# Several key blocks in one PSUM tile per softmax step of a neighbourhood attention on eight Trainium2 cores

### What does this kernel compute?

```python
GRID_W = 64; NA_ROWS = 8; NA_COLS = 16; NA_HEADS = 4; HEAD_DIM = 128; PAST_LEN = 512; DEC_SEQ = 1024

def natten_latent(q, k, v, kc, vc, rpb):
    ...
    row_idx = np.clip(r - wr // 2, 0, rows - wr)[:, None] + np.arange(wr)
    ...
    s_loc = jnp.einsum('brcqhd,brckhd->bhrcqk', qb, k_blk) * scale + bias
    s_ctx = jnp.einsum('brcqhd,blhd->bhrcql', qb, kc) * scale
    p = jax.nn.softmax(jnp.concatenate([s_loc, s_ctx], axis=-1), axis=-1)
    o = (jnp.einsum('bhrcqk,brckhd->brcqhd', p[..., :n_loc], v_blk)
         + jnp.einsum('bhrcql,blhd->brcqhd', p[..., n_loc:], vc))
```

### Which lines change?

A step may now hold a list of key blocks and a list of value blocks. The `G` blocks of a step write their scores side by side into one PSUM bank (`G*n` columns), one bias operation and one exponential treat them all, and the value and row-sum matmuls are then issued block by block as before. A query row with an even first key row makes one step of 4 blocks; one with an odd first row makes three steps, of 1, 3 and 1 blocks. The bias of a group is a strided view of the bias table. Other attention calls keep one block for each step.

```diff
         def emitS(st):
             kT, kR, q, qR, n, off, bias, bR, v, vR = st
-            if n <= 170:
-                ps_ap, ps_b = K.pslot()
-            else:
-                ps = K.psum()
-                ps_ap, ps_b = ps.ap, ps.b
-            mm(ps_ap[:, :n], kT, q, True, True, kR + qR, [ps_b], True)
+            kTs = kT if isinstance(kT, list) else [kT]
+            G = len(kTs)
+            ps = K.psum()
+            ps_ap, ps_b = ps.ap, ps.b
+            for j in range(G):
+                mm(ps_ap[:, j * n:(j + 1) * n], kTs[j], q, True, True, kR + qR, [ps_b], j == G - 1)
             pi = nxt("pt", NPT)
+            w = G * n
             if bias is not None:
                 a = tmp()
-                stt(Tp[a][:, :n], ps_ap[:, :n], SCL, bias, ALU.mult, ALU.add, [ps_b] + bR, [TpB[a]])
-                act(pTt[pi][:, :n], Tp[a][:, :n], AF.Exp, [TpB[a]], [pTB[pi]])
...
+                stt(o_, i_, SCL, bias, ALU.mult, ALU.add, [ps_b] + bR, [TpB[a]])
+                act(pTt[pi][:, :w], Tp[a][:, :w], AF.Exp, [TpB[a]], [pTB[pi]])
...
-            mm(O.ap[:, off:off + n], v, pTt[cur][:, :n], i == 0, last, vR + [pTB[cur]], [O.b], False)
-            mm(Rr.ap[:, off:off + n], ONb, pTt[cur][:, :n], i == 0, last, [pTB[cur], csB], [Rr.b, O.b], True)
+            for j in range(G):
+                lj = last and j == G - 1
+                mm(O.ap[:, off:off + n], vs[j], pTt[cur][:, j * n:(j + 1) * n], i == 0 and j == 0, lj, vR + [pTB[cur]], [O.b], False)
+                mm(Rr.ap[:, off:off + n], ONb, pTt[cur][:, j * n:(j + 1) * n], i == 0 and j == 0, lj, [pTB[cur], csB], [Rr.b, O.b], j == G - 1)
...
-                        for (m, sidx) in lst:
-                            steps.append((kT[:, h, m * 128:(m + 1) * 128], [RgB[4]], q64, [RgB[3]], 64, r * 64,
-                                          bias[:, sidx, :], [TpB[ibs]], vv[:, m, h * 128:(h + 1) * 128], [RgB[5]]))
+                        def grp(sub):
+                            ...
+                        if R0 % 2 == 0:
+                            grp(lst)
+                        else:
+                            grp(lst[0:1])
+                            grp(lst[1:4])
+                            grp(lst[4:5])
```

More of the change, by code:

```diff
@@ L551, in emitS @@
             kT, kR, q, qR, n, off, bias, bR, v, vR = st
-            if n <= 170:
-                ps_ap, ps_b = K.pslot()
-            else:
-                ps = K.psum()
-                ps_ap, ps_b = ps.ap, ps.b
-            mm(ps_ap[:, :n], kT, q, True, True, kR + qR, [ps_b], True)
+            kTs = kT if isinstance(kT, list) else [kT]
[4 more added lines that the diff above has]
+                mm(ps_ap[:, j * n:(j + 1) * n], kTs[j], q, True, True, kR + qR, [ps_b], j == G - 1)
             pi = nxt("pt", NPT)
+            w = G * n
             if bias is not None:
                 a = tmp()
-                stt(Tp[a][:, :n], ps_ap[:, :n], SCL, bias, ALU.mult, ALU.add, [ps_b] + bR, [TpB[a]])
-                act(pTt[pi][:, :n], Tp[a][:, :n], AF.Exp, [TpB[a]], [pTB[pi]])
+                if G > 1:
+                    o_ = Tp[a][:, :w].rearrange("p (g t) -> p g t", g=G)
+                    i_ = ps_ap[:, :w].rearrange("p (g t) -> p g t", g=G)
+                else:
+                    o_, i_ = Tp[a][:, :w], ps_ap[:, :w]
+                stt(o_, i_, SCL, bias, ALU.mult, ALU.add, [ps_b] + bR, [TpB[a]])
+                act(pTt[pi][:, :w], Tp[a][:, :w], AF.Exp, [TpB[a]], [pTB[pi]])
             else:
-                act(pTt[pi][:, :n], ps_ap[:, :n], AF.Exp, [ps_b], [pTB[pi]], scale=SCL)
+                act(pTt[pi][:, :w], ps_ap[:, :w], AF.Exp, [ps_b], [pTB[pi]], scale=SCL)
             return pi
@@ L570, in attn @@
             kT, kR, q, qR, n, off, bias, bR, v, vR = steps[i]
+            vs = v if isinstance(v, list) else [v]
+            G = len(vs)
             last = i == nst - 1
-            mm(O.ap[:, off:off + n], v, pTt[cur][:, :n], i == 0, last, vR + [pTB[cur]], [O.b], False)
-            mm(Rr.ap[:, off:off + n], ONb, pTt[cur][:, :n], i == 0, last, [pTB[cur], csB], [Rr.b, O.b], True)
+            for j in range(G):
+                lj = last and j == G - 1
+                mm(O.ap[:, off:off + n], vs[j], pTt[cur][:, j * n:(j + 1) * n], i == 0 and j == 0, lj, vR + [pTB[cur]], [O.b], False)
+                mm(Rr.ap[:, off:off + n], ONb, pTt[cur][:, j * n:(j + 1) * n], i == 0 and j == 0, lj, [pTB[cur], csB], [Rr.b, O.b], j == G - 1)
             cur = nx
@@ L729, in branchB @@
                             lst = [(m0, 14)] + [(m0 + c, 2 * (m0 + c) - rr + 7) for c in (1, 2, 3)] + [(m0 + 4, 15)]
-                        for (m, sidx) in lst:
-                            steps.append((kT[:, h, m * 128:(m + 1) * 128], [RgB[4]], q64, [RgB[3]], 64, r * 64,
-                                          bias[:, sidx, :], [TpB[ibs]], vv[:, m, h * 128:(h + 1) * 128], [RgB[5]]))
+                        bias2 = bias.rearrange("p (a two) t -> p a two t", two=2)
+                        def grp(sub):
+                            ms = [m for (m, _) in sub]
+                            s0 = sub[0][1]
+                            if len(sub) == 1:
+                                bv = bias[:, s0, :]
+                            else:
+                                bv = bias2[:, s0 // 2: s0 // 2 + len(sub), s0 % 2, :]
+                            steps.append(([kT[:, h, m * 128:(m + 1) * 128] for m in ms], [RgB[4]], q64, [RgB[3]], 64, r * 64,
+                                          bv, [TpB[ibs]], [vv[:, m, h * 128:(h + 1) * 128] for m in ms], [RgB[5]]))
+                        if R0 % 2 == 0:
+                            grp(lst)
+                        else:
+                            grp(lst[0:1])
+                            grp(lst[1:4])
+                            grp(lst[4:5])
                     attn(steps, 512, catT[:, 4 + h, qs], [catB[4 + h]], gT[:, h, qs], [RgB[0]])
```

### Where does the old version spend its time?

The page is one execution under the profiler, slowest core; times in us unless marked ns, Lnnn a source line. Parts: engine busy times, 40 slices in busy tenths (PEclk is TensorE's granted clock), DMA queues, the critical chain, the costliest instruction groups (busy, mean ns, idle before and its releaser), DMA issues.

```text
span 9524.3 us, 123243 instructions; the slowest of 8 cores (9473.9 to 9524.3 us)
## 1 busy us (share of the span) xinstructions
PE 6528.3 (69%) x36024; PEld 3172.0 (33%) x36024; DVE 3985.7 (42%) x8614; ACT 3112.7 (33%) x7118; POOL 426.0 (4%) x804
## 2 busy tenths in 40 slices
PE   2478577793657867787475777778566577567875
PEld 1134333342223333433232333344332233224442
DVE  1342625524334263551523444463163345336353
ACT  1421425323242143532423223443043323144341
POOL 1000000000000000000000000000100000000000
PEclk9789588795778868788587877869768786786977
DMA  9323162126522224114452224312734122631225
GB/s 210 57 56 58 42 139 47 35 50 108 143 50 48 54 61 119 41 35 85 78 150 56 45 40 107 82 33 38 125 75 117 45 45 47 163 88 35 38 41 157
DMA packets 263495, 724.43 MB, mean 76 GB/s; under 512 B 30656, under 2 KB 52160, under 8 KB 262848
## 3 DMA queue, kind: packets, MB, share of 16 engines
q0 software_dynamic: 115200, 413.71, 24.9%
q1 hardware_dynamic: 147648, 302.85, 10.0%
HBM read 1012.54 MB, written 117.57 MB: 119 GB/s over the span
## 4 chain that ended last, share of the span: by engine, by line
PE 49%; DVE 19%; DMA 12%; ACT 9%; issue 9%; DVEq 0%; POOL 0%; SPq 0%; ACTq 0%; POOLq 0%
PE ps L417 49%; DMA W<-ada_wT 4%; DVE T L576 4%; DMA xsc<-T 4%; DVE T L423 4%; ACT T L420 3%; DVE T L438 3%; DVE T L433 2%; ACT L420 2%; DMA T<-x0T 2%; DVE St L433 1%; DMA T<-xsc 1%; DVE T L641 1%; DMA yT<-T 1%; ACT Stb L420 1%
## 5 line engine op out<-in xcount | busy, mean ns | idle before, releaser
L417 PE MATMUL ps<-xmT,W 128*128 128x512 bf16 x9728 | 2272.1, 393 | 497.4 <-ACT xmT L420 258.4
L417 PEld LDWEIGHTS ps<-xmT,W 128*128 128x128 bf16 x9728 | 977.3, 101 | 1765.2 <-issue 735.1
L417 PE MATMUL ps<-W,xmT 128*128 128x512 bf16 (+1 forms) x6144 | 1273.9, 370 | 79.7 <-DVE R L441 60.5
L417 PE MATMUL ps<-R 128*128 128x64 bf16 (+3 forms) x2880 | 644.5, 284 | 605.1 <-ACT R L420 248.6
L417 PE MATMUL ps<-catT,W 128*128 128x512 bf16 x4096 | 975.6, 394 | 8.8 <-ACT catT L420 8.4
L576 DVE RECIPROCAL T<-ps 128x256 f32<-128x256 f32 (+1 forms) x192 | 439.5, 2289 | 1069.3 <-PE ps L417 1068.1
L417 PEld LDWEIGHTS ps<-W,xmT 128*128 128x128 bf16 x6144 | 614.0, 100 | 742.3 <-issue 139.7
L420 ACT ACTIVATE T<-T 128x512 bf16<-128x512 f32 (+3 forms) x448 | 322.5, 721 | 1427.6 <-DMA xsc<-T 973.0
L420 ACT ACT_TABLE_LOAD x313 | 401.6, 1283 | 933.2 <-PE ps L417 713.7
L420 ACT ACTIVATE R<-ps 128x512 bf16<-128x512 f32 (+1 forms) x576 | 310.1, 548 | 1164.4 <-PE ps L417 1162.8
L423 DVE TENSOR_TENSOR T<-T 128x1024 f32<-128x1024 f32 (+1 forms) x336 | 350.8, 1044 | 758.8 <-ACT T L420 747.1
(11 more groups left out here) (112 smaller groups left out, 6880.0 us busy)
## 6 DMA issues: line engine op xcount, KB each, us to landing
W<-w_inT POOLq DMA_DIRECT2D x448, 512.0 KB, 9.1
W<-ada_wT POOLq DMA_DIRECT2D x192, 512.0 KB, 17.7
W<-w_outT POOLq DMA_DIRECT2D x128, 512.0 KB, 11.7
xsc<-T SPq DMA_DIRECT2D x256, 256.0 KB, 3.9
T<-xsc SPq DMA_DIRECT2D x128, 512.0 KB, 5.4
T<-xsc SPq DMA_DIRECT2D x192, 256.0 KB, 3.5
T<-x0T SPq DMA_DIRECT2D x64, 512.0 KB, 12.8
T<-x0T SPq DMA_DIRECT2D x64, 256.0 KB, 3.1
```

What stands on the lines that cost most here:

```text
L417: K.op("pe", lambda: nc.tensor.matmul(out, lhsT, rhs, start=st, stop=sp, skip_group_check=True), R, Wr, inc, c=c)
```

### What were the times without the change?

| | |
|---|---|
| time, median of 2 runs | 9601.81 us (9527.23 to 9676.39) |
| the profiled execution: its own time | 9525.5 us |
| its span on the slowest core | 9524.3 us |
| granted TensorE clock, mean of that core | 0.784 |
| PE (TensorE matmul) busy | 6528.3 us (69%) |
| DVE (VectorE) busy | 3985.7 us (42%) |
| ACT (ScalarE) busy | 3112.7 us (33%) |
| chain that ended last, by engine | PE 49%, DVE 19%, DMA 12%, ACT 9%, issue 9% |
| scalar_tensor_tensor of 128x512 out of PSUM (L433, with mod), mean | 750 ns |
| exponential of 128x512 out of PSUM (L420, in the last layer's local attention), mean | 597 ns |
| reciprocal at the end of a call (L576), 128x512, mean | 3358 ns |

### What was predicted before the run?

It took the fixed cost of small bias operations and exponentials to bound the local steps, not TensorE. Savings of 3.4 and 2.2 us in each of 32 calls, 180 us off 9525 us, gave 9345 us, between 9260 and 9450 us.

### What happened to the run time?

The kernel now needs 1.9% less time.

The ratio of the time after to the time before is 0.9805, with a 95% interval of 0.9742 to 0.9869. Applied to the 9525.5 us of the profiled execution before, 0.9805 gives 9340 us. The four executions of the changed kernel that this ratio rests on took 9346 to 9413 us.

A forecast was written before the change was run, and what follows sets the result against it.

The forecast's parts named there:

- Nothing else runs beside it: Local attention, 32 calls: from one reciprocal to the next a call takes 19.8 us, with no other work alongside.
- Step one: Local steps: 34 bias operations of 224 ns and 34 exponentials of 256 ns, with their gaps, fill 9.7 us.
- Step two: TensorE in the local steps: operands ready, 64-column matmuls start 0.06 us apart, 102 in about 6 us.
- Step three: Call boundary: new O and Rr fall on the old ones, cached-key scores run during the reciprocal; about 2.2 us a call.
- Step four: Local steps after the wide matmuls: 12 grouped steps take about 6.3 us instead of 9.7 us; 3.4 us saved a call.
- The feared side: Coarse steps leave TensorE waiting about 1.4 us at each of 12, neighbouring projections disturbed: 9620 us; slower by over 2%, chance 0.03.

### Why was the prediction right, and where its reasons were wrong?

Forecast were 180 us off, by 5.6 us in each of 32 calls of the local attention (a call runs from one reciprocal to the next); 178 us were measured (9500 to 9321 us). The place was right: the gain lies in these calls. The total was right by luck. A call that stands alone fell from 19.5 to 12.6 us, 6.9 us and not 5.6, and 32 of them would have made 221 us. But only 24 calls gained that much (165 us). In each layer the last of the eight calls, beside which 32 projection matmuls of the next branch run, took 2.9 us less (28.1 us in place of 31.0 us), and the stretch behind it took 2.9 us more; before the first of the six intervals some 3 us were won (13 us in four layers). "Nothing else runs beside it" was read from one call in the middle of a layer and doesn't hold for the last.

**The main cause.** Most of the time comes from packing four score blocks into one PSUM bank behind one wait of TensorE, and from the deeper buffers that come with it, not from the smaller number of bias operations and exponentials. With four blocks to a bank but all 34 bias operations, 34 exponentials and their waits by block, a call took 13.5 us and the kernel 9332 us; that keeps 168 of the 178 us. With one block to a bank, but T and pT buffers about as deep as in the changed kernel (and fewer waits of VectorE and ScalarE for themselves), it took 17.0 us and 9433 us. In this order of steps, the 6.9 us of a call are 0.8 for the bank rotation, 1.7 for the deeper buffers, 3.5 for the packed bank and 0.9 for the rest; the 178 us are 5, 62, 101 and 10. The second row is rough: the schedule orders the instructions anew in each of these kernels, the mask addition was also tied to the reciprocal in the first of the two, and the part of a layer outside the six calls moved by up to 10 us, 40 us in all. The last 0.9 us aren't shown to be the elementwise operations: that kernel also had 22 more waits of TensorE a call, and at the price below they would make 1.1 us.

**Step one, "the local steps are bound by the fixed cost of small operations", failed.** 34 operations at about 0.27 us filled the 9.7 us of local steps nearly exactly, and I took that for the bound. But the spacing was set from outside: with the scores packed, the same 64-column bias operations ran 0.16 us apart, and the exponentials 0.15 us apart, once their inputs were there. Doing the bias operations block by block in the changed kernel took 0.7 us more a call and cost nothing at the end (9318 us).

The Trainium skill, "ScalarE: Activation LUTs", section "What ACT_TABLE_LOAD costs", says that back-to-back activations overlap by about 93 ns; the trace agrees, 0.24 us for one and 0.15 us from start to start. A product of count and duration is therefore too long for a row of them.

**Step two, "TensorE isn't the limit: it starts 64-column matmuls 0.06 us apart", failed.** The two matmuls it rested on stood in a stretch with a backlog, behind wide matmuls and at the lower level of the clock (granted 0.50; at the higher level it is 0.03 us). In the steady part, score and value matmuls each stood behind a wait and started 0.10 to 0.13 us after the one before, so that a block took TensorE 0.25 us: the same pace as the other two engines. The chain of waits showed it, with pieces such as 18 matmuls in 1.66 us, 0.092 us each, through most of the local steps. Giving the changed kernel 44 satisfied waits a call on TensorE, with the same instructions in the same order, cost 2.1 us a call and 67 us in all, 0.048 us a wait. Between one and four blocks to a bank, with the waits of the value matmuls by block in both, only 22 waits differ, some 1.1 us at that price. The other 2.4 of the 3.5 us are not explained: the depth of the score banks (4 blocks in flight or 16), the new order, or the clock may make them (granted 0.70 with one block and 0.84 with four, mean of the calls of all cores).

The clock is a rival that no run held still. It rose from 0.59 to 0.80 in six calls. By the slower execution of the changed kernel (0.68 and 13.0 us, against 0.80 and 12.6 us) that would be worth some 0.7 us of the 6.9 us, by the scatter of the calls within its faster execution 1.3 us; both are estimates. Behind a wait it can do little: in the kernel before, the distances of 0.10 and 0.13 us are the same at both levels.

The Trainium skill, "TensorE: Matmul & The Clock Gate", section "Wait — 56ns, not 53.3ns?", puts the smallest distance between two matmuls at about 25 ns; the trace agrees for matmuls without a wait at the higher level of the clock (0.03 us).

**Step three, the bank rotation (scores of the next call in banks that are free before the reciprocal), was mis-sized: 2.2 us a call forecast, 0.8 us measured alone, 1.1 us in the grouped kernel, and in all 5 and 3 us, less than single dies differ.** The mechanism is there: the wide matmuls start 1.4 us sooner. But two of the four wide scores had free banks before the change too, and all four now lie in the tail of the call, ahead of the reciprocal. What the calls still gained was lost before the next attention began: with the rotation alone, the stretch from a layer's first reciprocal here to the first of the next attention took 302.2 us in place of 303.2 us. Which wait there takes it back was not traced.

**Step four, the saving in the local steps, was mis-sized the other way:** 3.4 us a call forecast, 5.8 us measured with the old rotation kept (19.5 to 13.7 us). Beside the wrong bound, one more thing was missed. The prediction put the local part behind the wide part, but the two overlap, and more so after the change: of the 35 matmuls that the chain counts in the first 4.8 us after the product, only 8 are wide; the other 27 are score matmuls and value pairs of local groups, where there were 13 before.

**The feared side didn't come.** Twelve coarse steps were to leave TensorE waiting some 1.4 us at each. With four banks of four blocks it is far enough ahead; in the call shown, the chain waits in the local part for a single bias operation, 0.4 us.

### What carries over to other kernels?

When three engines of a pipeline all run at one pace, durations don't tell which sets it. Look for small matmuls that start further apart than two without a wait, and count the waits of TensorE for each block. Here it paid to pack small score matmuls by fours behind one wait and into one bank, even where the elementwise work stayed as fine as it was. Before summing the gain of a freed wait, ask which work had already been filling it. And before multiplying the gain of a call by their number, look at the first and the last of a row: other work may run beside them.

### What did the runs show of the hardware that I hadn't expected?

- A satisfied wait in front of a small matmul isn't free: 44 of them in a call of 12.6 us cost 0.048 us each, and a pair of 64-column matmuls behind one comes every 0.12 us in place of 0.06 us.
- That distance doesn't follow the clock. In the kernel before, the medians behind a wait are 0.10 us (after a row-sum matmul) and 0.13 us (after a score matmul) at both levels of the clock, while 64-column matmuls without a wait start 0.03 us apart at the higher level and 0.05 us at the lower in a backlog.
- VectorE's and ScalarE's 64-column operations last 0.22 and 0.24 us but can start 0.16 and 0.15 us apart when their inputs are ready, also where each exponential waits for its own bias operation.
- The granted clock of the six calls rose from 0.59 to 0.80 of full speed (the levels are 1.2 and 2.4 GHz, the stretch is a mix) when TensorE's idle and waiting time shrank. In an execution of the changed kernel at 0.68 in this stretch, a call took 13.0 us against 12.6 us.
